# The third value chunk of each linear-attention unit, summed behind the unit's output products

## The edit

In each GLA unit the call that sums the third value chunk moves from in front of the output products, and of the wait for the previous unit's normalised outputs, to behind both heads' output products. Nothing is added and nothing is left out.

```diff
             pe.wait_ge(st_ready, 8 * u + 8)
             if u:
                 normalise(15 + u)
-            v_chunks(34 + 3 * u, 1)
             if u:
                 pe.wait_ge(nev_done, outputs_done(16 + u))
             for par in range(2):
...
                 t.then_inc(go_done, 1)
+            v_chunks(34 + 3 * u, 1)
         slot(GLA_SLOT + 16)
```

## The computation

```python
# samples: attention over 4096 past tokens of each of 8 samples
k_past = cache_k[li, page_table].reshape(Bd, P, DA_HEADS, 2 * DA_DH)
v_past = cache_v[li, page_table].reshape(Bd, P, DA_HEADS, DA_VD)
a = diff_probs(logits(q1, kp1, kn1), logits(q2, kp2, kn2), lam)
out = einsum('bhqk,bkhd->bqhd', a[..., :P], v_past) + einsum('bhqk,bkhd->bqhd', a[..., P:], v_new)

# prompt: gated linear attention in chunks of 16 tokens
att = where(causal, einsum('bchk,bshk->bhcs', qe, ke), 0.0)
o = einsum('bhcs,bshv->bchv', att, vc) + einsum('bchk,bhkv->bchv', qe, S)
S = exp(b_last)[..., None] * S + einsum('bshk,bshv->bhkv', kd, vc)
o = rmsnorm(o, g_gla) * silu(g_og)
```

## The kernel as it stood

| | |
|---|---|
| median of three runs | 1508.99 us (1508.52 to 1518.43) |
| the profiled execution | 1519.64 us, span 1517.6 us |
| busy share of the span | PE 92%, weight loads 83%, DVE 58%, ACT 34%, POOL 22% |
| mean granted TensorE clock | 0.943 |
| the eight GLA units in the trace | about 361 to 499 us |
| DMA share in the stretches 381 to 398, 398 to 419, 419 to 433 us | 0.94, 0.87, 0.51 |
| DMA share in the stretches 433 to 451, 451 to 469, 469 to 485, 485 to 499 us | 0.94, 0.78, 0.79, 0.99 |

### Its profile

How to read it: one execution, slowest core, us unless ns; L and a number is a source line. 1 busy time by engine, 2 the same in 40 slices (tenths; PEclk the granted TensorE clock), 3 DMA queues, 4 the chain that set the end, 5 groups by cost and what they waited for, 6 DMA issues and landing times.

```text
span 1517.6 us, 26186 instructions
## 1 busy us (share of the span) xinstructions
PE 1394.1 (92%) x11360; PEld 1260.6 (83%) x11360; DVE 881.0 (58%) x1161; ACT 514.1 (34%) x841; POOL 334.8 (22%) x268
## 2 busy tenths in 40 slices
PE   5999967787687899999999999899989999999997
PEld 5999833345343598999999999899989999999997
DVE  4799888776776527435344443789455343352443
ACT  3422254433242434212222122477443121221233
POOL 1577677776755100000000000000000000000000
PEclk8999978897777899999999999999999999999999
DMA  8688689998878721322332231222322233223211
GB/s 297 238 304 279 240 315 393 366 373 314 337 304 301 284 92 57 112 84 84 100 97 84 84 108 61 94 73 85 96 72 86 84 96 100 84 84 111 84 57 57
DMA packets 126856, 249.32 MB, mean 164 GB/s; under 512 B 5251, under 2 KB 107415, under 8 KB 110096
## 3 DMA queue, kind: packets, MB, share of 16 engines
q0 software_dynamic: 18432, 134.23, 23.4%
q1 hardware_dynamic: 105180, 109.46, 22.4%
q10 hardware_dynamic: 3132, 3.98, 0.9%
HBM read 239.99 MB, written 7.73 MB: 163 GB/s over the span
## 4 chain that ended last, share of the span: by engine, by line
PE 56%; issue 26%; DVE 7%; POOL 4%; DMA 3%; ACT 2%; another core or an unknown queue 0%; POOLq 0%; ACTq 0%; SPq 0%; DVEq 0%
PE PS L1910 45%; DMA KV<-in_cache_v,CIDX 3%; POOL PROD L698 2%; PE PS L2117 2%; DVE SC L1372 2%; PE PS L2201 1%; POOL KV L770 1%; PE PS L2278 1%; DVE ST L1610 1%; DVE SC L1384 1%; PE PS L1894 1%; DVE PROD L1382 1%; DMA XIN<-in_x_prompt 1%; PE PS L2222 1%; PE PS L2016 1%
## 5 line engine op out<-in xcount | busy, mean ns | idle before, releaser
L1910 PE MATMUL PS<-H_hi,W_hi 128*128 128x260 f32 x1936 | 399.9, 287 | 11.5 <-DVE H_lo L1347 9.7
L1910 PE MATMUL PS<-H_hi,W_lo 128*128 128x260 f32 x1936 | 394.8, 284 | 0.0
L1910 PE MATMUL PS<-H_lo,W_hi 128*128 128x260 f32 x1936 | 394.5, 284 | 0.0
L1910 PEld LDWEIGHTS PS<-H_hi,W_hi 128*128 128x128 f32 x1936 | 303.3, 190 | 15.6 <-issue 14.8
L1910 PEld LDWEIGHTS PS<-H_hi,W_lo 128*128 128x128 f32 x1936 | 301.9, 190 | 0.0
L1910 PEld LDWEIGHTS PS<-H_lo,W_hi 128*128 128x128 f32 x1936 | 301.7, 190 | 0.0
L1305 DVE TENSOR_TENSOR W_lo<-RAW,W_hi 128x2048 fp32r<-128x2048 f32 x90 | 206.2, 2292 | 115.4 <-ACT W_hi L828 113.3
L828 ACT ACTIVATE W_hi<-RAW 128x2048 fp32r<-128x2048 f32 x89 | 169.9, 1909 | 269.9 <-PE PS L1910 265.5
L1910 PE MATMUL PS<-U_hi,W_lo 128*128 128x260 f32 x1024 | 206.4, 283 | 0.0
L1910 PE MATMUL PS<-U_lo,W_hi 128*128 128x260 f32 x1024 | 206.0, 283 | 0.0
L1910 PE MATMUL PS<-U_hi,W_hi 128*128 128x260 f32 x1024 | 206.0, 282 | 0.0
(11 more groups left out here) (314 smaller groups left out, 1496.3 us busy)
## 6 DMA issues: line engine op xcount, KB each, us to landing
RAW<-in_w_up SPq DMA_DIRECT2D x32, 1024.0 KB
RAW<-in_w_down SPq DMA_DIRECT2D x32, 1024.0 KB
RAW<-in_w_in_even SPq DMA_DIRECT2D x13, 1024.0 KB
RAW<-in_w_in_odd SPq DMA_DIRECT2D x8, 1024.0 KB
RAW<-in_w_out_even SPq DMA_DIRECT2D x4, 1024.0 KB
RAW<-in_w_out_odd SPq DMA_DIRECT2D x4, 1024.0 KB
x_saved<-X ACTq DMA_DIRECT2D x1, 2080.0 KB, 12.6
X<-x_saved SPq DMA_DIRECT2D x1, 2080.0 KB, 7.8
```

Of the source, the lines that this page charges most:

```text
L1910: t = MM_(PS[:, 2 * bank + j, 0:HALF], w[:, ch.slot, k, cols], x[:, k, halves[j]], start=k == 0 and n == 0, stop=k == KT - 1 and n == 2)
```

## On the chip

Run time stayed within half a per cent, down by 0.28%.

The changed kernel takes 1509.33 us (median of 14 runs, 1504.86 to 1515.10). The kernel before, run beside it, takes 1513.14 us (median of 14 runs, 1508.52 to 1518.43); the 1508.99 us of the first three runs were at the low end of that. The ratio is 0.9972 with a 95% interval of 0.9959 to 0.9986: 0.28% or 4.2 us faster (1513.14 x 0.0028).

A forecast was written before the change was run, and what follows sets the result against it. No engine was taken as full in the GLA units; a ring from output products over copies and clamp to inner products bound them. Unit terms summed to 5.5 us, taken as 4.5 for later load waits: 1504.5 us, between 1497 and 1511.

The forecast's parts named there:

- the main term: Third GLA unit: moving the value chunk that waited 5.36 us for its weights from GpSimd was to gain 4.5 us.
- small ones: Other GLA units: sixth to gain 1 us, fifth and eighth some 0.3 each, second to lose about 0.6.
- the base: Time of the whole kernel before the change, taken as 1508.99 us, the median of three runs.
- the loss in the second unit: Second GLA unit: the moved chunk would stand between the last outputs and the inner products, costing about 0.6 us.
- The move takes a wait out of the way from the outputs to the next inner products: GLA units: inner products waited for VectorE's clamp in seven units, 13.2 us in all; the chunk leaves that ring.
- The third unit gains 4.5 us: Third GLA unit: output products begin at 407.9, not 414.5; next inner products start at about 414.5, not 418.98.
- the late copy that it went by: Second GLA unit: ScalarE's copy of the last outputs at 396.69, used for the loss of about 0.6 us.
- The fifth gives 0.3, the sixth 1, the eighth 0.3; the first, fourth and seventh nothing: Sixth: about half the chunk's 1.87 us comes back; fifth and eighth some 0.3 each; VectorE sets the others' end, 0.
- The sum is 5.5 us: All eight GLA units: their gains and the second unit's loss together were to give 5.5 us.
- 1 us is lost to later waits for loads: GLA units: DMA engines over 0.75 busy in most, so some gain becomes load waits, lowering 5.5 us to 4.5.
- 1504.5 us: Whole kernel: forecast time after a gain of 4.5 us; chance 0.92 for a change within 1%.
- On the other side: Each GLA unit: chunk's buffer released 2 to 4 us later, GpSimd's loads slip, inner products wait 1 us: 1517 us.

## Looking back

### Why the prediction was right on the main term and wrong on small ones and on the base

The main cause of the gain is one wait in one of the eight GLA units (gated linear attention, a block of 128 tokens and a pair of heads each). In the third unit the third value chunk stood 5.36 us for its weights, which GpSimd spreads behind a product and two issues of loads, and the output products stood behind it in TensorE's order. These are GpSimd's rows before the change:

```profile
407.20 2.35 POOL L698 TENSOR_TENSOR PROD<-KV,QB 128x1024 f32<-128x1024 f32 x1 [2.55 <-DVE SC L1372]
...
409.72 1.05 POOL L770 DMA_INDIRECT KV<-in_cache_k,CIDX  x1 [0.16 <-POOL PROD L698]
...
411.08 0.94 POOL L770 DMA_INDIRECT KV<-in_cache_v,CIDX  x1 [0.30 <-DVE SC L1372]
412.02 0.39 POOL L716 COPY PM<-SC 128x128 f32<-128x128 f32 x1
```

Behind the outputs, the same chunk waits while ScalarE copies and VectorE clamps. With the chunk moved in that unit alone the kernel took 0.9976 of its time before (0.9956 to 0.9996); with it moved in the seven others and left in the third, 1.0017 (0.9999 to 1.0034); with nothing moved and only those weights spread one chunk earlier, 0.9972 (0.9949 to 0.9994), the same as the change's 0.9972 (0.9959 to 0.9986). Earlier weights and the move together gave 0.9971 (0.9949 to 0.9992).

Two terms of the forecast failed. The base was taken as 1508.99 us, where 14 runs gave 1513.14 us. And the loss in the second unit was put at 0.6 us, where the traces show 2.7 us, at a lower clock of TensorE that the forecast did not count.

Point by point:

- *The move takes a wait out of the way from the outputs to the next inner products.* Right: the inner products' wait for the clamp fell from 13.2 us in seven units to 5.1 us in two.
- *The third unit gains 4.5 us.* Right in mechanism and size. With the weights at their old time the unit took 21.40 and 19.75 us in the old order (two traces), and 15.70 and 16.55 us moved (two others): 4.5 us less in the mean. The outputs began when the normalised outputs were there, as forecast.
- *The second unit loses 0.6 us, since the chunk now stands between the last outputs and the next inner products.* The sign was right, the size was not, and the late copy that it went by does not give it. In three traces with the old order there it took 16.39, 14.24 and 14.24 us, in three with the chunk moved 19.32, 16.91 and 16.74: 2.7 us more in the mean. By the old trace itself the chunk would have cost nothing in its new place: the outputs ended at 394.67, so a chunk of 1.06 us would have been done before ScalarE began its last copy at 396.69. That copy was late by a wait of 1.97 us whose releaser the profile does not name, and the other two traces with the old order do not have it. What the three longer traces share is that the outputs and the chunk ran at TensorE's lower clock. Output products of one head took 0.66 us in the three old orders and 1.10 us in the three moved ones, and the chunk 1.06 to 1.07 us against 1.93 to 1.94 us. These are the moved order (first), with the chunk moved in all units but the third, and the old order (second), with it moved in the third alone:

```profile
394.56 0.79 PE L2218 MATMUL PS<-GVT,ATTM 128*128 128x128 f32 x2 [1.75 <-ACT PJ L982]
...
395.28 1.10 PE L2223 MATMUL PS<-ST,QZ 64*32 64x128 f32 x16
...
398.07 1.93 PE L2117 MATMUL PS<-KV,PM 128*32 128x512 f32 x8
```

```profile
394.59 1.07 PE L2117 MATMUL PS<-KV,PM 128*32 128x512 f32 x8
...
396.21 0.66 PE L2223 MATMUL PS<-ST,QZ 64*32 64x128 f32 x16
```

- *The fifth gives 0.3, the sixth 1, the eighth 0.3; the first, fourth and seventh nothing.* In the means of three old and three moved traces the sixth gave nothing (18.99 and 19.14 us): in the trace of the changed kernel the chunk behind the outputs took 1.86 us at the lower clock, more than copy and clamp (0.28 and 0.42 us), and stayed on the chain. The fourth lost 0.6 us (14.13 and 14.69). The seventh gave 0.5 and the eighth 0.9. The fifth gave 2.5 us in the mean, but its values overlap, and they go with TensorE's mean granted clock in the unit, given here as a share of 2.4 GHz. Moved, it took 13.48 and 13.92 us at 0.91 and 0.87, but 16.42 us at 0.71; in the old order it took 15.62, 17.59 and 18.22 us at 0.75, 0.71 and 0.63. At the one clock that both orders have, 0.71, the moved unit is 1.2 us shorter, one trace against one, so whether it gains by its own move is left open. The forecast put these seven at 1 us of gain together; the run that moved just these measured 2.6 us of loss (-0.2 to +5.2), so it shows no gain in them.
- *The sum is 5.5 us, of which 1 us is lost to later waits for loads.* The 4.5 us forecast stand against 4.2 us measured, but by another sum, and that they come so close is partly luck. In the means of the traces the third unit gave 4.5 us and the other seven 0.3 us together, with the open 2.5 us of the fifth in it. The two parts run alone, 3.6 us of gain with the third unit's move and 2.6 us of loss with the seven others, leave 1 us; their intervals (0.6 to 6.7 us of gain, -0.2 to 5.2 us of loss) are too wide to tell this from 4.2 us. So that the seven give nothing net is not shown to better than a few us.
- *1504.5 us.* The step that failed here is the base: 4.5 us were taken from 1508.99 us, the median of three runs; 14 runs of the same kernel gave 1513.14 us. The changed kernel took 1509.33 us, inside 1497 to 1511 but 4.8 us above the forecast, and that is the difference of the two medians of before (4.15 us) and a little more. From 1513.14 us the same 4.5 us would have given 1508.64 us.
- *On the other side, the buffers come free later and loads slip.* It did not happen to a size that shows: GpSimd's issues waited 3.0 us for value chunks in the GLA units before and 3.4 us after. It has other waits in front of its loads, for VectorE's sums above all (33.0 us before, 29.4 us after). TensorE's own waits for value chunks that had not landed did rise, from 1.5 to 4.4 us, but they were 4.6 us with the chunk moved in the third unit alone and 2.8 us with it moved in the seven others, so they do not follow the number of moves. The 1 us set aside for later loads is shown by no run.

### What to carry to other kernels

When an engine works in order, ask of each piece of work that waits there who stands behind it and what it waits for. Moving the piece back and making what it waits for earlier are two cures of the same wait, and here either gave the whole gain; the second needs no new order on the engine that waits. A piece that already runs in an idle time of its engine has little to gain by a move: the second unit, where the chunk stood so, grew 2.7 us longer. And a base from three runs that spread by 0.7% is no firmer than the gain that is looked for.

### What the runs showed of the hardware

In the second unit TensorE's granted clock made up most of what the move lost. In two traces with the chunk moved, TensorE stood idle 1.75 and 1.97 us in front of the output products, and then did nearly all of these and the chunk behind them at a granted clock of 0.50, which is 1.2 GHz. In the three traces with the old order it stood idle 0.1 to 1.0 us between the chunk and the output products, and did these at 1.00, which is 2.4 GHz. These are three rows of the view by stretches, each for the whole second unit: in the old order, with the chunk moved in the third unit alone (first), and in the moved order, with it moved in all units but the third (second) and in all units with the weights spread earlier (third). The columns are the stretch, its us, busy us of PE, weight loads, DVE, ACT and POOL with counts, granted clock as a share of 2.4 GHz, DMA share and GB/s:

```profile
384.61:398.85 14.24, 11.86 (x103) 6.30 (x104) 12.18 (x23) 4.87 (x15) 11.03 (x10) 0.82 0.95 353
```

```profile
383.43:400.34 16.91, 13.77 (x104) 6.75 (x104) 13.42 (x24) 4.84 (x14) 11.97 (x11) 0.70 0.98 363
```

```profile
381.39:398.13 16.74, 13.94 (x103) 6.87 (x103) 13.40 (x24) 4.84 (x14) 11.96 (x11) 0.70 0.94 355
```

Nearly the same work keeps TensorE busy for 1.9 to 2.1 us more at the lower clock, of 2.5 to 2.7 us that the unit is longer. That the idle time made the clock fall is read from three traces against three and was not tried by itself; in the trace of the changed kernel the unit's second value chunk, behind a wait of 2.28 us for its load, already took 1.91 us, against 1.06 to 1.07 us in the others. The Trainium skill, on the page "TensorE: Matmul & The Clock Gate", section "HAM oscillation — how this bites in real kernels", describes a kernel whose waits for loads between groups of products throttle the engine to half its clock, so that the next group starts slow. The rows agree, with 1.10 us against 0.66 us for the same output products, though two of these waits were for ScalarE and not for a load.
